# Second mixer of a three-part network: who computes the decays, the middle tap and the weight remainders

**Trace summary.** One profiled execution on the slowest core, in us unless ns is written; L12 is line 12 of the kernel. 1 busy time (PEld: TensorE's weight loads), 2 busy tenths in 40 slices (PEclk: granted clock), 3 DMA queues, 4 the chain that ended last, 5 costly groups with the idle time before them and its releaser, 6 DMA issues.

```text
span 4063.0 us, 40509 instructions
## 1 busy us (share of the span) xinstructions
PE 3594.5 (88%) x16514; PEld 2876.2 (71%) x16514; DVE 2243.3 (55%) x3212; ACT 1379.0 (34%) x1834; POOL 1210.1 (30%) x361
## 2 busy tenths in 40 slices
PE   5888699996898997999899989998598888999998
PEld 4777578884777776888676777786476556777886
DVE  4777643337898987775575236543526885233113
ACT  3555432223333333222335233223432332333222
POOL 0000034442443542444223434443131001343442
PEclk9999799997999998999899999998798998999999
DMA  3111022222222321333210224322120001222221
GB/s 115 52 52 44 25 77 94 103 86 69 83 83 73 99 88 68 129 134 111 71 50 32 86 101 154 133 100 84 53 87 17 17 27 42 104 94 83 93 94 62
DMA packets 56376, 322.16 MB, mean 79 GB/s; under 512 B 5584, under 2 KB 7808, under 8 KB 21248
## 3 DMA queue, kind: packets, MB, share of 16 engines
q1 hardware_dynamic: 56192, 319.57, 22.1%
HBM read 315.22 MB, written 4.34 MB: 79 GB/s over the span
## 4 chain that ended last, share of the span: by engine, by line
PE 67%; DVE 22%; ACT 6%; issue 3%; DMA 1%; DVEq 0%; POOL 0%; SPq 0%; ACTq 0%
PE banks L528 10%; PE banks L530 10%; PE banks L529 10%; PE banks L549 9%; PE banks L550 9%; PE banks L551 9%; DVE c_acc L2993 3%; ACT work L300 2%; DVE work L617 2%; DVE ff_mod_sums L1228 1%; ACT gla_ex L300 1%; DVE work L696 1%; ACT w_hi L300 1%; DVE m_xs L1792 1%; PE banks L2878 1%
## 5 line engine op out<-in xcount | busy, mean ns | idle before, releaser
L507 POOL TENSOR_TENSOR w_lo<-stage,w_hi 128x2048 fp32r<-128x2048 f32 (+2 forms) x243 | 1070.8, 4407 | 2420.2 <-ACT w_hi L300 2420.2
L549 PE MATMUL banks<-u_hi,w_hi 128*128 128x512 f32 x1712 | 676.4, 395 | 40.8 <-DVE u_lo L585 34.9
L550 PE MATMUL banks<-u_lo,w_hi 128*128 128x512 f32 x1712 | 671.9, 392 | 0.0
L551 PE MATMUL banks<-u_hi,w_lo 128*128 128x512 f32 x1712 | 671.1, 392 | 0.0
L300 ACT ACTIVATE w_hi<-stage 128x2048 fp32r<-128x2048 f32 (+2 forms) x267 | 485.2, 1819 | 491.8 <-PE banks L530 356.8
L528 PE MATMUL banks<-u_hi,w_hi 128*128 128x512 f32 (+1 forms) x1176 | 473.9, 403 | 9.3 <-DVE u_lo L585 6.5
L529 PE MATMUL banks<-u_lo,w_hi 128*128 128x512 f32 (+1 forms) x1176 | 463.8, 394 | 0.0
L530 PE MATMUL banks<-u_hi,w_lo 128*128 128x512 f32 (+1 forms) x1176 | 463.2, 394 | 0.0
L549 PEld LDWEIGHTS banks<-u_hi,w_hi 128*128 128x128 f32 x1712 | 325.0, 190 | 118.3 <-issue 51.1
L551 PEld LDWEIGHTS banks<-u_hi,w_lo 128*128 128x128 f32 x1712 | 324.7, 190 | 68.6
L550 PEld LDWEIGHTS banks<-u_lo,w_hi 128*128 128x128 f32 x1712 | 325.1, 190 | 67.9 <-issue 0.8
(11 more groups left out here) (393 smaller groups left out, 5996.2 us busy)
## 6 DMA issues: line engine op xcount, KB each, us to landing
stage<-weights SPq DMA_DIRECT2D x247, 1024.0 KB, 4.8
m_decayed<-running_sums SPq DMA_DIRECT2D x32, 512.0 KB, 5.3
ff_mod_w<-mod_weights SPq DMA_DIRECT2D x13, 1024.0 KB, 6.4
ffn_mod_w<-mod_weights SPq DMA_DIRECT2D x11, 1024.0 KB, 6.9
stage<-weights SPq DMA_DIRECT2D x10, 256.0 KB, 3.1
stage<-weights SPq DMA_DIRECT2D x8, 288.0 KB, 3.1
x<-x_t SPq DMA_DIRECT2D x1, 2048.0 KB, 8.9
x_saved<-x SPq DMA_DIRECT2D x1, 2048.0 KB, 6.2
```

What stands on the lines that cost most here:

```text
L507: q.e.tensor_tensor(K.w_lo[:, b, 0:n], K.stage[:, st, 0:n], K.w_hi[:, b, 0:n].bitcast(F32), SUB).then_inc(*K.inc(name, s))
L549: pe.e.matmul(dst[j], hi, X.hi[:, k, :], start=k == 0, stop=False)
L550: pe.e.matmul(dst[j], hi, X.lo[:, k, :], start=False, stop=False)
L551: m = pe.e.matmul(dst[j], lo, X.hi[:, k, :], start=False, stop=k == w.kt - 1)
```

**Old kernel.**

| | before |
|---|---|
| time, median of 3 runs | 4067.15 us (4065.21 to 4067.2) |
| the profiled execution's own time | 4064.33 us |
| its span | 4063.0 us |
| busy in the span: TensorE, VectorE, ScalarE, GpSimd | 3594.5, 2243.3, 1379.0, 1210.1 us |
| granted TensorE clock, mean of the span | 0.943 |
| 1010 to 1570 us, busy of 560 us: TensorE, VectorE, ScalarE, GpSimd | 494.4, 492.1, 207.4, 243.4 us |

**Task.**

```python
xbc = jax.nn.silu(dwconv_centred(xbc, conv_w, conv_b))          # 5 taps along the tokens
...
a_cum = jnp.cumsum(la, axis=-1)                                  # la = dt * a, negative
lmat = jnp.exp(jnp.where(lower, a_cum[..., :, None] - a_cum[..., None, :], -jnp.inf))
cb = jnp.einsum('bclgn,bcsgn->bgcls', cc, bc)
y_diag = jnp.einsum('bgjcls,bcsgjp->bclgjp', cb[:, :, None] * lmat, xd)
...
y_off = einsum(cc, h_in) * exp(a_cum)
y = ssd_chunked(forward) + flip(ssd_chunked(flipped)) + xs * d_skip
y = group_rmsnorm(y * silu(z), norm_w)
return y @ w_out
```

**Patch.** Four things are done. The remainders of the weights from `m_z` of group 0 to the last `m_out` (30 slots) are taken on VectorE. The middle tap of the convolution and its bias are one activation (Identity with scale and bias) on ScalarE, on which VectorE's other four taps then build. The exponents of a head are taken on ScalarE as Relu(own sum - running sum), one activation per direction and chunk (eight of 128 x 128), then one Exp with scale -1 over both directions; there is no merging copy, as the masked scores are zero on the other side. E and W become one tile `EW` of 128 x 2 x 512, and the Exp of `m_decayed` comes after that of the pair.

```diff
-VECTOR_SLOTS = range(0, 24)
+def by_vector(K, s):
+    dt, last = K.slot_of(("m_dt",)), K.slot_of(("m_out", GROUPS - 1))
+    return s < 24 or dt + LEAD < s <= last
...
# tensor: outputs
-                mm(y[rows, sl], xd[0][:, k, hc], W[:, sl], start=True, stop=False)
-                m = mm(y[rows, sl], xd[1][:, k, hc], E[:, sl], start=False, stop=False)
+                mm(y[rows, sl], xd[0][:, k, hc], pair[:, 0, sl], start=True, stop=False)
+                m = mm(y[rows, sl], xd[1][:, k, hc], pair[:, 1, sl], start=False, stop=False)
...
# vector: conv
-        ve.wait_ge(*K.filled(key))
-        step(ts(dst, bank, tap[2], K.column("conv_b", tile), MUL, ADD))
+        ve.wait_ge(*K.at("m_middle_tap", key))
...
# vector: project, setup, project_z, out
+            if c0 == 0:
+                weights_vector(K, ve, key)
...
+    K.n_used["ve"] = K.slot_of(("m_dt",))
+    weights_vector(K, ve, ("m_dt",))
...
+        weights_vector(K, ve, ("m_z", g))
...
+        weights_vector(K, ve, ("m_out", g))
...
# vector: decays, all of it
-            tt(chunked(E), chunked(ce[:, 0, :]), column_of(j, 0), SUB)
-            tt(chunked(W), chunked(ce[:, 1, :]), column_of(j, 1), SUB).then_inc(*K.inc("m_diff", (n, 0)))
-            ve.wait_ge(*K.at("m_diff", (n, 0)))
-            ve.e.copy_predicated(chunked(E), K.levels[:, len(SUB_LEVELS):, :].to_broadcast([P, NT, P]),
-                                 chunked(W)).then_inc(*K.inc("m_diff", (n, 1)))
...
# vector: weighted
-            step(tt(W, E, cbs[0][:, :], MUL))
-            tt(E, E, cbs[1][:, :], MUL).then_inc(*K.inc("m_weighted", n))
+            tt(pair[:, 0, :], pair[:, 0, :], cbs[0][:, :], MUL)
+            tt(pair[:, 1, :], pair[:, 1, :], cbs[1][:, :], MUL).then_inc(*K.inc("m_weighted", n))
...
# scalar: the middle tap, one step ahead of silu in project
+    def middle(key, tile, dst):
+        ac.wait_ge(*K.filled(key))
+        act(dst, K.bank(key), ACT.Identity, scale=K.column("conv_w", 2 * 32 + tile),
+            bias=K.column("conv_b", tile)).then_inc(*K.inc("m_middle_tap", key))
...
+                middle(*held[-1])
+            if len(held) > 1:
+                silu(*held[-2])
+            held.append((name, tile, dst))
+            yield
+        middle(*held[3])
+        silu(*held[2])
+        silu(*held[3])
...
# scalar: decays
-            ac.wait_ge(*K.at("m_diff", (n, 0)))
+            if n == 0:
+                ac.wait_ge(*K.emptied(("mt1",)))
+            if n >= 2:
+                ac.wait_ge(*(K.at("m_first_head", n - 2) if n % 2 == 0 else K.filled(("my", (n - 2) // 4, (n - 2) % 4 // 2))))
+            for d in range(2):
+                for k in range(NT):
+                    sl, col = slice(k * P, (k + 1) * P), row[d] + j
+                    m = act(pair[:, d, sl], ce[:, d, sl], ACT.Relu, scale=-1.0, bias=M["tok"][:, 1, k, col:col + 1])
+            m.then_inc(*K.inc("m_fall", n))
+            ac.wait_ge(*K.at("m_fall", n))
+            act(pair, pair, ACT.Exp, scale=-1.0).then_inc(*K.inc("m_exp", n))
             act(ce, ce, ACT.Exp).then_inc(*K.inc("m_decayed_exp", n))
-            ac.wait_ge(*K.at("m_diff", (n, 1)))
-            act(E, E, ACT.Exp).then_inc(*K.inc("m_exp", n))
```

More of the change, by code:

```diff
@@ L320, in __init__ @@
         self.plan = weight_plan()
+        self.places = {slot[0]: s for s, slot in enumerate(self.plan)}
         self.cols, n_cols = column_plan()
@@ L435, in turn_of, with slot_of @@
         return s
+    def slot_of(self, key):
+        return self.places[key]
     def use(self, pe, key):
@@ L490, in weights_pool @@
         K.n_ahead["po"] = s + 1
-        if s not in VECTOR_SLOTS:
+        if not by_vector(K, s):
             weights_low(K, po, s)
@@ L498, in weights_vector @@
         K.n_ahead["ve"] = s + 1
-        if s in VECTOR_SLOTS:
+        if by_vector(K, s):
             weights_low(K, ve, s)
@@ L504, in weights_low @@
     n, b, st = K.slot_size(s), s % N_SPLIT, s % N_STAGE
-    name = "weights_lo_ve" if s in VECTOR_SLOTS else "weights_lo"
+    name = "weights_lo_ve" if by_vector(K, s) else "weights_lo"
     q.wait_ge(*K.at("weights_hi", s))
@@ L511, in weights_split @@
 def weights_split(K, s):
-    return K.at("weights_lo_ve" if s in VECTOR_SLOTS else "weights_lo", s)
+    return K.at("weights_lo_ve" if by_vector(K, s) else "weights_lo", s)
 def feature(K, pe, key, w, c, X, tags, width=P, n=T, c0=0, held=False):
@@ L1446, in mamba_tensors @@
     M["cbs"] = [s("cb_f", [P, T]), s("cb_b", [P, T])]
-    M["pair"] = [(s(f"E{i}", [P, T])[:, :], s(f"W{i}", [P, T])[:, :]) for i in range(2)]
+    M["pair"] = [s(f"EW{i}", [P, 2, T])[:, :, :] for i in range(2)]
     M["decayed"] = [s(f"decayed{i}", [P, 2, T])[:, :, :] for i in range(3)]
@@ L1555, in outputs @@
             n = 4 * g + j
-            (E, W), ce, key = M["pair"][n % 2], M["decayed"][n % 3], ("my", g, j // 2)
+            pair, ce, key = M["pair"][n % 2], M["decayed"][n % 3], ("my", g, j // 2)
             if j % 2 == 0:
@@ L1624, in mamba_vector @@
     acum, tok, H, xd, cbs = (M[n] for n in ("acum", "tok", "H", "xd", "cbs"))
-    dt_tok, ac_tok, dec_tok = (tok[:, i, :, :] for i in range(3))
+    dt_tok = tok[:, 0, :, :]
     def step(m):
@@ L1649, in project @@
                                               (sd["x"][:, 0, :], sd["x"][:, 1, :], sd["B"][:, :], sd["C"][:, :])):
+            if c0 == 0:
+                weights_vector(K, ve, key)
             if held:
-                if g >= 2:
-                    ve.wait_ge(*K.at("split_lo", (("m", g - 2), 1)))
                 conv(*held)
@@ L1726, in heads @@
             return t.rearrange("p c (h q) -> p c h q", h=4)
[L1728 to L1738, removed]
-            tt(chunked(E), chunked(ce[:, 0, :]), column_of(j, 0), SUB)
-            tt(chunked(W), chunked(ce[:, 1, :]), column_of(j, 1), SUB).then_inc(*K.inc("m_diff", (n, 0)))
-            ve.wait_ge(*K.at("m_diff", (n, 0)))
-            ve.e.copy_predicated(chunked(E), K.levels[:, len(SUB_LEVELS):, :].to_broadcast([P, NT, P]),
-                                 chunked(W)).then_inc(*K.inc("m_diff", (n, 1)))
         for d in range(2):
             which = GLA_SIDES[d]
-            if d == 1:
-                decays(0)
             yield
@@ L1769, in weighted @@
             n = 4 * g + j
-            E, W = M["pair"][n % 2]
+            pair = M["pair"][n % 2]
             ve.wait_ge(*K.at("m_exp", n))
             ve.wait_ge(*K.emptied(("mcb", g)))
-            step(tt(W, E, cbs[0][:, :], MUL))
-            tt(E, E, cbs[1][:, :], MUL).then_inc(*K.inc("m_weighted", n))
+            tt(pair[:, 0, :], pair[:, 0, :], cbs[0][:, :], MUL)
+            tt(pair[:, 1, :], pair[:, 1, :], cbs[1][:, :], MUL).then_inc(*K.inc("m_weighted", n))
         for j in range(HEADS_PER_GROUP):
             weighted(j)
-            if j + 1 < HEADS_PER_GROUP:
-                decays(j + 1)
             yield
@@ L1827, in mamba_scalar, with silu @@
     K.enter(ac, "ffn0")
-    def silu(key, dst):
+    def middle(key, tile, dst):
+        ac.wait_ge(*K.filled(key))
+        act(dst, K.bank(key), ACT.Identity, scale=K.column("conv_w", 2 * 32 + tile),
+            bias=K.column("conv_b", tile)).then_inc(*K.inc("m_middle_tap", key))
+    def silu(key, tile, dst):
         ac.wait_ge(*K.emptied(key))
@@ L1833, in project @@
     def project(g):
-        sd, held = M["side"][g % 2], None
-        for (key, c0, name), dst in zip(m_projections(g), (sd["x"][:, 0, :], sd["x"][:, 1, :], sd["B"][:, :],
-                                                           sd["C"][:, :])):
+        sd, held = M["side"][g % 2], []
+        for (key, c0, name), tile, dst in zip(m_projections(g), (2 * g, 2 * g + 1, 16 + g, 24 + g),
+                                              (sd["x"][:, 0, :], sd["x"][:, 1, :], sd["B"][:, :], sd["C"][:, :])):
             if c0 == 0:
@@ L1839, in project @@
             if held:
-                silu(*held)
-            held = (name, dst)
+                if g >= 2:
+                    ac.wait_ge(*K.at("split_lo", (("m", g - 2), 1)))
+                middle(*held[-1])
+            if len(held) > 1:
+                silu(*held[-2])
+            held.append((name, tile, dst))
             yield
-        silu(*held)
+        middle(*held[3])
+        silu(*held[2])
+        silu(*held[3])
         yield
@@ L1863, in ssd @@
     def ssd(g):
+        row = M["row"](g)
         if g:
@@ L1872, in decays @@
             n = 4 * g + j
-            (E, W), ce = M["pair"][n % 2], M["decayed"][n % 3]
+            pair, ce = M["pair"][n % 2], M["decayed"][n % 3]
             ac.wait_ge(K.sem(f"m_sums{n % 3}_loaded"), 16 * (n // 3 + 1))
-            ac.wait_ge(*K.at("m_diff", (n, 0)))
+            if n == 0:
[9 more added lines that the diff above has]
+            act(pair, pair, ACT.Exp, scale=-1.0).then_inc(*K.inc("m_exp", n))
             act(ce, ce, ACT.Exp).then_inc(*K.inc("m_decayed_exp", n))
-            ac.wait_ge(*K.at("m_diff", (n, 1)))
```

(1 more changed line is left out.)

**Estimate beforehand.** In the second mixer TensorE was taken as nearly full, waiting mostly on equally full VectorE, 63 us winnable. Two thirds won, setup cost and clock gain about cancelling: 4067 - 42 = 4025 us, range 4003 to 4058 us.

**Effect.** The kernel now needs 0.6% less time.

| | before | after |
|---|---|---|
| median, runs of both kernels on one chip | 4066.18 us | 4042.07 us (4039.71 to 4043.22) |
| the profiled execution's own time, its span | 4064.33, 4063.0 us | 4042.25, 4041.0 us |

The ratio is 0.994, with a 95% interval of 0.9923 to 0.9958: 24 us less. The prediction was 4025 us, in a range of 4003 to 4058 us.

The account below looks back on a forecast made before the run.

Parts of the forecast that it names:

- TensorE waited mostly for VectorE: Second mixer, 1010 to 1570 us: VectorE busy 492 of 560 us; TensorE's waits for weighting and norm, 63 us, could be won.
- The stretching of the last product of a head's weighting, 56 us: Weighting product takes 2.43 us against 0.68 us, held up by GpSimd's remainders; some 56 us expected to mostly go.
- VectorE would lose about 100 us: Second mixer: 123 us of work leave VectorE, 69 us come, most stretching goes; about 100 us or more less.
- the predicated copy: VectorE's merging copy in the second mixer, counted as 53.9 us of the 123 us of work taken off.
- their 69 us of work alone: Cost on VectorE of the 30 moved weight remainders, at 2.29 us each.
- ScalarE would stay under 60%: Second mixer: ScalarE, busy 207 of 560 us, gains 88 us for heads and 19 us of middle taps.
- Eight Relu: Exponents of a head on ScalarE, estimated at 0.29 us per Relu; with a wider Exp about 2.7 us per head.
- The way to a slower end: Exponents reach the heads late on ScalarE: 2 us on each of 32 heads, nothing won, 4131 us; slower had chance 0.10.
- 3 us for early remainders: VectorE's setup chain before the first group pays some 3 us for remainders taken early.
- two thirds of 63 us, 42 us, as won: Second mixer: of TensorE's waits for weighting (41.1 us) and norm (22.3 us), two thirds, 42 us, would be won.
- a steadier clock: TensorE's steadier clock returns about as much as the some 3 us the setup chain pays.

**Why the prediction was right in direction and range, and 17 us too hopeful.**

The main cause of the 24 us gained: 30 weight remainders of 4.66 us each left GpSimd, and with them went the collisions that had held VectorE up at the places where TensorE waits for it. With the exponents and the middle tap moved but the remainders left on GpSimd, the kernel took 4066.2 us, no less than the kernel before. With the remainders on GpSimd cut to 32 of 2048 columns and nothing moved at all, it took 4033.7 us, 32 us less; GpSimd's own time went there too, but in the kernel before no wait of TensorE, VectorE or ScalarE in this stretch is put down to GpSimd. The exponents and the tap were needed for another reason: with the remainders moved to VectorE alone, the kernel took 4068.9 us. Taking work off VectorE makes the room in its queue that the remainders need, with their waits for the high parts (about 75 us of waiting for the 30 of them when they were moved alone, about 35 us in the change); it was worth nothing by itself.

How this shows in the trace of the kernel before (start us, us, engine, line), at the gating ahead of a norm:

```profile
1214.28 4.99 POOL L507 TENSOR_TENSOR w_lo<-stage,w_hi 128x2048 fp32r<-128x2048 f32 x1
...
1215.56 4.26 DVE L1792 TENSOR_TENSOR m_xs<-m_xs,m_z 128x512 f32<-128x512 f32 x1
...
1219.85 0.63 ACT L300 ACTIVATE work<-m_xs 128x512 f32<-128x512 f32 x1 [4.32 <-DVE m_xs L1792]
```

GpSimd's remainder ends at 1219.27 us, the gating product, whose like takes 0.69 us when GpSimd is idle, at 1219.82 us, and ScalarE squares its result at once for the norm that TensorE waits for. With the short remainders this product took 1123 ns in the mean, in the kernel before 2684 ns. The Trainium skill's page "SBUF — State Buffer" (Who interferes with whom) says that a VectorE instruction with two SBUF inputs contends with a GpSimd instruction that reads SBUF, and that the order of issue decides which of the two blocks. The traces agree on both sides: VectorE's 0.42 us update took 2.63 us behind GpSimd, and GpSimd's 2.40 us product took 3.15 us behind VectorE.

Point by point:

- That TensorE waited mostly for VectorE, which was as full as TensorE, and that GpSimd stretched VectorE's instructions: right. The stretching of the last product of a head's weighting, 56 us, went as forecast (77.9 to 21.8 us busy); 10 us came back at the first product (30.2 to 40.6 us).
- That VectorE would lose about 100 us: right in size (492.1 to 390.7 us in the stretch of the heads). That this is a gain in itself was a flaw: the kernel with even less work on VectorE (exponents and tap moved, remainders not) gained nothing. Of the 53.9 us of the predicated copy, which the forecast counted as work, about half was stretching too: with the remainders on GpSimd cut short the same copies took 28.3 us. And the remainders were priced at their 69 us of work alone, without VectorE's wait for their high parts.
- That ScalarE would stay under 60%: right, 316.7 of 560 us. Eight Relu took 2.44 us in a row, where 2.3 had been estimated. The way to a slower end, ScalarE late for the heads at 4131 us, did not come: only 8.0 us of waits, in two places, were for GpSimd's product behind its later Exp of `m_decayed`.
- That the setup ahead of the first group would pay 3 us for early remainders: wrong as a sum, TensorE's wait for it fell from 22.0 to 17.8 us. With the remainders moved alone it was 18.7 us, with the exponents and the tap moved alone 20.3 us, and with the remainders cut short on GpSimd and nothing moved 13.5 us. So the early remainders may well cost VectorE some us here (18.7 against 13.5), but the collisions that left with them had cost more; each figure is from one trace.
- The failed step is the term "two thirds of 63 us, 42 us, as won", where the 63 us were TensorE's waits for the weighting of the heads (41.1 us) and for the norm (22.3 us). Of these two the norm's wait was won whole (22.3 to 1.2 us), and the heads' wait not at all (41.1 us, then 38.6 and 8.0 us). Norm, heads and setup together come to 19.8 us less, most of the 24 us gained. The prediction took the heads' wait to go with the stretching by the remainders, but a group's first head stands behind a chain on VectorE (norm, states, tokens) into which GpSimd's own products with C fall, and these were not moved. With those products cut to 16 of 512 tokens, the heads' wait fell to 14.2 us for VectorE and the time to 4003.1 us, below the forecast.
- That a steadier clock would give some 3 us back: wrong as far as the rows go. The granted clock from 1010 to 1545 us is 0.95 in both kernels. Before, most groups had two stretches of about 3.5 us at 0.50, one behind the norm's wait and one at the first head's; in the change they have one of about 7 us at the first head's. With GpSimd's products cut short, where the first head's wait is short, the clock is 1.00 over a group.

What stays open: how much of the 69 us of remainders on VectorE the changed kernel still pays for; the run with short remainders was 8 us faster than the change, but it differs from it in the exponents and the tap too. The middle tap was not tried alone. The products with C were cut short only in the changed kernel, and with GpSimd's time as well as the collisions; only the unchanged 8.0 and 7.8 us of waits for them speak against their time as the cause.

**What to carry to other kernels.**

When an engine looks full, compare the mean of an instruction with its minimum, or with its like, before counting it as work: here 2.43 us was 0.68 us of work and a wait for another engine's instruction, and taking true work away gained nothing while taking the collision away gained 32 us. A wait of TensorE is won only if what stands in front of that very wait is removed; a sum of waits with one releaser can have several causes. Moving work to an engine that runs in program order costs the wait for its input as well as its duration, 2.3 us of work and about 2.5 us of waiting for each slot in the run with nothing else moved.

**What the runs showed of the hardware.**

The blocking works both ways and needs no large instruction: a 2.40 us GpSimd product held a VectorE update of 128 x 256 elements for 2.2 us beyond its own 0.42. VectorE instructions with one operand in PSUM were not held: with the exponents and the tap moved and the remainders left on GpSimd, four additions from a bank took the usual 2.47 us from 1237.76 us on, right beside a remainder that ran from 1237.74 to 1242.26 us. The product behind them, with both operands in SBUF, was: it started at 1240.14 us and took 2.65 us instead of 0.68, to 0.5 us after the remainder's end. And a short wait came with a lower clock. In the changed kernel a group has about 5 us of TensorE waiting for its first head. In one group TensorE stood from 1220.96 to 1226.20 us, and the granted clock was 0.50 (1.2 GHz instead of 2.4) from about 1223.5 to 1230.5 us, a tenth of the group, which makes 0.95 over it; with GpSimd's products cut short, two waits of 0.93 and 0.94 us left the clock at 1.00.
